# Hybrid encoder layer on eight cores: the front rewritten with channels on partitions, projection and mixing in one block

## What was changed

`stage_a` and `stage_mix` give way to one function, `stage_front`, with a single block in which each engine's instructions of the projection are followed by those of the mixing.

- The host hands the frames over transposed (`x_ctx` [32, 128, 16, 128], channels on partitions), w_in cut in chunks of [128, 16, 128], the cached keys transposed (`ckT`), and takes the new keys transposed (`k_pT`, `k_sT`).
- The sum of squares of a frame is a matmul with a matrix of ones over 16 chunks, and the normed frames `hT` come in tiles of 512 columns. Nothing is transposed on TensorE any more.
- Keys and queries come out with the head's channels on partitions (weights stationary, 512 or 384 frames moving); their norm is square (ScalarE), ones-matmul, logarithm and exponential (ScalarE), scaling (VectorE). Values come out with frames on partitions, from `hT` read at a step of two columns.
- All queries are projected at the end of the projection, from the own frames kept in SBUF (`hown`, which replaces `h_keep`); w_in's key chunks are overwritten by the query chunks.
- In the mixing the keys and values of a head have one buffer, in four quarters, in place of two buffers; the two query halves are taken in the order (1, 0); the convolution's matmuls begin at unit 0, up to 7 for each unit in place of 8; its weights go through four single buffers. Keys are read at a step of two columns.
- The sample's cached keys go straight into the score matmuls; the first two key and the first five value loads are issued 24 units ahead (before, the values at the sample part's start and behind the convolution).

```diff
-    din("x_ctx", [4096, D]); din("x_smp", [64, D]); din("ck", [4096, 1024]); din("cv", [4096, 1024])
-    din("w_in", [D, 6144])
+    din("x_ctx", [32, 128, 16, 128]); din("x_smp", [128, 16, 64])
+    din("ckT", [16, 128, 8, 256]); din("cvP", [16, 128, 2, 1024])
+    din("w_inc", [48, 128, 16, 128]); din("w_v", [2, 128, 16, 512])
...
+        jobs = [("K", 0, h) for h in range(4)]
+        for h in range(8):
+            jobs.append(("K", 1, h))
+            if h + 4 < 8:
+                jobs.append(("K", 0, h + 4))
+        for t in range(9):
+            if t >= 2:
+                jobs += [("K", t, h) for h in range(8)]
+            for half in range(2):
+                if t < 8:
+                    jobs += [("V", t, (half, q, m)) for q in range(2) for m in range(2)]
+                else:
+                    jobs.append(("V", 8, (half, 0, 0)))
+        jobs += [("Q", ct, h) for h in range(8) for ct in range(3)]
...
+        for it in range(first_smp - 6):
+            fill[it] = min({0: 7, 128: 6, 256: 5, 384: 4}[units[it]['c0']], 1152 - n)
...
+            for h in range(8):                                   # GpSimd: query weights over the key weights
+                pool.wait_ge(s_K, no[at["K", 8, h]] + 1)
+                pool.dma_start(out=wk[h], in_=d["w_inc"][h]).then_inc(s_wq[h], 16)
...
+            def sums(a):                                         # TensorE: sum of squares of a frame
+                n = cols(a)
+                pe.wait_ge(s_xq, a + 1)
+                if a >= 1:
+                    pe.wait_ge(s_lx, a)
+                for k in range(16):
+                    ins = pe.matmul(pX1[:, (a % 4) * 128:(a % 4) * 128 + n], lhsT=onesb[:, :], rhs=xsq[:, k, :n], start=k == 0, stop=k == 15)
+                ins.then_inc(s_ss, 1)
+
+            def key_sums(n, w):                                  # TensorE: over a head's channels
+                pe.wait_ge(s_kq, n + 1)
+                if n >= 2:
+                    pe.wait_ge(s_ln, n - 1)
+                pe.matmul(pN[n % 2][:, :w], lhsT=onesb[:, :], rhs=ksq[n % 2][:, :w], start=True, stop=True).then_inc(s_N, 1)
...
+                if kind == "V":
+                    if n >= 2:
+                        pe.wait_ge(s_ve, n - 1)
+                    out = pV[n % 2]
+                else:
+                    if n >= 3:
+                        pe.wait_ge(s_kn, n - 2)
+                    out = pK[n % 3]
...
+                    for k in range(16):
+                        if k == 8 and pend:
+                            key_sums(*pend.pop(0))
+                        if kind == "K":
+                            ins = pe.matmul(out[:, :w_], lhsT=wk[a][:, k, :], rhs=hT[t % 2][:, k, :w_], start=k == 0, stop=k == 15)
+                        elif kind == "V":
+                            half, q, m = a
+                            R = 128 if t < 8 else 64
+                            lhs = hT[t % 2][:, k, q * 256 + m:q * 256 + m + 255:2] if t < 8 else hT[0][:, k, :64]
+                            ins = pe.matmul(out[:R, :], lhsT=lhs, rhs=wv[half][:, k, :], start=k == 0, stop=k == 15)
...
+            def factor(J):                                       # ScalarE
+                n, w_ = no[J], width(J)
+                act.wait_ge(s_N, n + 1)
+                if n >= 2:
+                    act.wait_ge(s_rk, n - 1)
+                act.activation(out=lnk[n % 2][:, :w_], in_=pN[n % 2][:, :w_], func=AF.Ln, scale=1.0 / 128, bias=EPS).then_inc(s_ln, 1)
+                act.wait_ge(s_ln, n + 1)
+                if n >= 2:
+                    act.wait_ge(s_kn, n - 1)
+                act.activation(out=rk[n % 2][:, :w_], in_=lnk[n % 2][:, :w_], func=AF.Exp, scale=-0.5).then_inc(s_rk, 1)
...
+                for k in range(0, 8) if what == "h0" else range(8, 16):   # VectorE: the normed frames
+                    ins = dve.scalar_tensor_tensor(out=hT[t % 2][:, k, i * 128:i * 128 + n], in0=xs[a % 2][:, k, :n], scalar=g1T[:, k:k + 1],
+                                                   in1=rbx[a % 2][:, :n], op0=ALU.mult, op1=ALU.mult)
...
+        def load_kv(sp, h, q):                                   # SyncE: one buffer, four quarters
+            if h == 0 and q == 3:
+                stored(sp, "kv")
+                sp.wait_ge(s_V, nv)
+            if h > 0:
+                s, P = (1, 4 * q) if q >= 2 else (0, 4 * q)
+                sp.wait_ge(s_O, unit_at[h - 1, s, P] + 1)
...
-                    pe.wait_ge(s_ck[c % 2], 16 * (c // 2 + 1))
-                    if c == 0:
-                        pe.wait_ge(s_co, 24)
-                    if c >= 1:
-                        pe.wait_ge(s_kTs[0], c)
-                        pe.wait_ge(s_kTs[1], c)
-                    for h in range(8):
-                        for m in range(2):
-                            ins = tr(pe, pC[h // 4][:, 2 * (h % 4) + m, :], kst[c % 2][:, m, h * 128:(h + 1) * 128])
-                    ins.then_inc(s_C, 1)
+                    pe.wait_ge(s_ck[c % 2], 16 * (c // 2 + 1))
+                    for m in range(2):
+                        for hh in range(8):
+                            ins = pe.matmul(pS[b][:, m, hh * 64:(hh + 1) * 64], lhsT=kc[c % 2][:, hh, m * 128:(m + 1) * 128],
+                                            rhs=qT[:, hh, 1024:1088], start=hh == 0, stop=hh == 7)
```

More of the change, by code:

```diff
@@ L86, in tr @@
[L86 to L104, removed]
@@ new lines, in stage_front @@
+        jobs += [("Q", ct, h) for h in range(8) for ct in range(3)]
+        NJ = len(jobs)
+        no, nk, nv = [], 0, 0
+        for kind, t, a in jobs:
+            if kind == "V":
+                no.append(nv)
+                nv += 1
+            else:
+                no.append(nk)
+                nk += 1
+        at = {job: J for J, job in enumerate(jobs)}
+        k_last = {t: no[at["K", t, 7]] for t in range(9)}
+        v_last = {t: no[at["V", t, (1, 1, 1) if t < 8 else (1, 0, 0)]] for t in range(9)}
@@ new lines, in stage_front, with width, put @@
+        tile_start = {t: at["K", t, 0] for t in range(9)}
+        q_cols = [[(0, 0, 3)], [(384, 3, 3)], [(768, 6, 2), (1024, None, 1)]]
+        q_span = [(0, 384), (384, 384), (768, 320)]
+        def width(J):
+            kind, t, a = jobs[J]
+            return 512 if t < 8 and kind == "K" else 64 if kind == "K" else q_span[t][1]
+        NP = 33
+        ev = {}
+        def put(J, what, a):
+            ev.setdefault(J, []).append((what, a))
+        for a in range(4):
+            for w_ in ("sq", "ss", "r", "h0", "h1"):
+                put(-1, w_, a)
@@ new lines, in stage_front @@
+        for a in range(4, 8):
+            put(a - 5, "sq", a)
+            for w_ in ("ss", "r", "h0", "h1"):
+                put(a - 4, w_, a)
+        for t in range(2, 9):
+            base, step = (tile_start[t] - 8, 2) if t == 2 else (tile_start[t] - 16, 4)
+            for i in range(4 if t < 8 else 1):
+                a = 4 * t + i
+                put(base + step * i - 1, "sq", a)
+                put(base + step * i, "ss", a)
+                put(base + step * i, "r", a)
+                put(base + step * i + step // 4, "h0", a)
+                put(base + step * i + step // 2, "h1", a)
@@ new lines, in stage_front @@
+        s_V = sem("V"); s_ve = sem("ve"); s_z = sem("z")
+        s_ks = [sem(f"ks{i}") for i in range(4)]; s_ko = [sem(f"ko{i}") for i in range(4)]
+        s_vs = [sem(f"vs{i}") for i in range(4)]; s_vo = [sem(f"vo{i}") for i in range(2)]
+        n_own, n_vst = {}, {}
+        i = 0
+        for kind, t, a in jobs:
+            if kind == "K":
+                n_own[t, a] = i
+                i += 1
+        i = 0
+        v_own = {}
+        for kind, t, a in jobs:
+            if kind == "V":
+                if t == 8 or a[1] == 1:
+                    v_own[t, a] = i
+                    i += 1
@@ L511, in stage_mix @@
+        NVO = i
+        i = 0
+        for kind, t, a in jobs:
+            if kind == "V" and t < 8 and a[2] == 1:
+                n_vst[t, a[0], a[1]] = i
+                i += 1
+        NVS = i
         units, seqs = [], []
         for h in range(8):
-            for s in range(2):
+            for s in (1, 0):
                 top = 8 * s + 7
@@ L525, in stage_mix @@
         last_of = {u['seq']: ui for ui, u in enumerate(units) if u['last']}
+        unit_at = {(u['h'], u['s'], u['P']): ui for ui, u in enumerate(units)}
         def c_of(P):
@@ L556, in stage_mix @@
         s_ps = sem("ps")
[L557 removed]
+        s_wc = [sem(f"wc{i}") for i in range(4)]; s_G = sem("G"); s_c = sem("c32")
         s_u = sem("u"); s_co = sem("co"); s_csq = sem("csq"); s_csum = sem("csum"); s_cs = sem("cs")
@@ L564, in stage_mix, with a_sp, load_x, store_k @@
             release += [(s_c, c + 1), (s_u, c + 1), (s_co, c + 1)]
+        consts = (("g1T", g1T), ("gqT", gqT), ("gkT", gkT), ("onesb", onesb), ("ident", identb), ("negT", negTb), ("negU", negUb),
```

(266 more changed lines are left out.)

1084 lines of the change are left out of this document (397 added, 687 removed).

## What the kernel has to compute

```python
D_MODEL, SEQ, BATCH = 2048, 4096, 2            # prompt; each core owns 1024 of its frames
DEC_BATCH, DEC_SEQ, PAST_LEN = 8, 64, 4096     # one running stream (sample) for each core
N_HEADS, HEAD_DIM, CONV_CH, CONV_WIDTH = 8, 128, 1024, 3

def stick_breaking(q, k, v, q_pos, k_pos):
    z = einsum('bqhd,bkhd->bhqk', q, k) / sqrt(HEAD_DIM)
    mask = k_pos[None, :] < q_pos[:, None]
    log_1mb = where(mask, log_sigmoid(-z), 0.0)
    after = cumsum(log_1mb, axis=3, reverse=True) - log_1mb
    w = where(mask, exp(log_sigmoid(z) + after), 0.0)
    return einsum('bhqk,bkhd->bqhd', w, v)

def hybrid_layer(x, k_past, v_past, conv_past, ...):
    hn = rmsnorm(x, g_norm1)
    q, k, v, gb, gc, hc = split(hn @ w_in)     # six times 1024 columns
    q = rmsnorm(q, g_q); k = rmsnorm(k, g_k)   # over the 128 channels of each head
    o_attn = stick_breaking_blocks(q, concat(k_past, k), concat(v_past, v))
    u = gc * hc
    o_conv = gb * conv3_causal(concat(conv_past, u), conv_w)
    mix = concat([rmsnorm(o_attn, g_attn_out), rmsnorm(o_conv, g_conv_out)])
    x = x + mix @ w_out
    h2 = rmsnorm(x, g_norm2)
    return x + (silu(h2 @ w_gate) * (h2 @ w_up)) @ w_down    # and k, v, new conv state
```

## Where the time went without the edit

| | |
|---|---|
| time, median of 3 | 2410.08 us (2403.95 to 2722.14) |
| the profiled execution's own time | 2407.68 us |
| its span, slowest core (core 7) | 2406.1 us (cores 2380.0 to 2406.1) |
| TensorE busy | 2150.0 us (89%) |
| VectorE, ScalarE, GpSimd busy | 984.7, 797.2, 339.5 us |
| DMA moved | 245.01 MB, mean 102 GB/s |
| HBM read, written | 313.95 MB, 48.05 MB |

### Profiler output for the unedited kernel

The page is one execution under the profiler, slowest core; times in us unless marked ns, Lnnn a source line. Parts: engine busy times, 40 slices in busy tenths (PEclk is TensorE's granted clock), DMA queues, the critical chain, the costliest instruction groups (busy, mean ns, idle before and its releaser), DMA issues. The chain is left out here.

```text
span 2406.1 us, 39296 instructions; the slowest of 8 cores (2380.0 to 2406.1 us)
## 1 busy us (share of the span) xinstructions
PE 2150.0 (89%) x13711; PEld 1254.6 (52%) x13711; DVE 984.7 (41%) x1959; ACT 797.2 (33%) x2027; POOL 339.5 (14%) x406
## 2 busy tenths in 40 slices
PE   2799999999958889888456989999999999999999
PEld 0344444444424445444244646666666666666666
DVE  1234444434346888888444643333333333200000
ACT  1244545445455667676453331111111111000000
POOL 2000000000012434343213420000000000000000
PEclk9899999999989999999778999999999999999999
DMA  9957656767394554430595963334345553155552
GB/s 182 178 97 132 92 117 117 110 101 116 62 156 91 79 72 62 62 62 19 98 167 128 197 167 71 71 72 74 75 75 99 95 95 71 48 125 127 123 127 63
DMA packets 165968, 245.01 MB, mean 102 GB/s; under 512 B 75600, under 2 KB 127568, under 8 KB 159440
## 3 DMA queue, kind: packets, MB, share of 16 engines
q0 software_dynamic: 83904, 119.55, 31.4%
q1 hardware_dynamic: 81872, 122.95, 23.0%
HBM read 313.95 MB, written 48.05 MB: 150 GB/s over the span
## 5 line engine op out<-in xcount | busy, mean ns | idle before, releaser
L430 PE MATMUL pKV<-reg,hnT 128*128 128x512 bf16 (+1 forms) x2112 | 481.9, 388 | 36.9 <-DMA reg<-w_in 36.9
L430 PEld LDWEIGHTS pKV<-reg,hnT 128*128 128x128 bf16 (+1 forms) x2112 | 208.4, 100 | 282.3 <-issue 58.3
L1112 PE MATMUL pA<-hb,wg 128*128 128x364 bf16 (+1 forms) x2112 | 346.0, 317 | 0.3 <-ACT hb L1159 0.3
L1124 PE MATMUL pC<-hb,wu 128*128 128x364 bf16 (+1 forms) x2112 | 346.0, 317 | 0.0
L1140 PE MATMUL pSS<-reg,mix 128*128 128x364 bf16 (+1 forms) x2112 | 324.6, 317 | 0.0
L1112 PEld LDWEIGHTS pA<-hb,wg 128*128 128x128 bf16 x2112 | 206.3, 98 | 118.5 <-issue 0.6
L1124 PEld LDWEIGHTS pC<-hb,wu 128*128 128x128 bf16 x2112 | 206.6, 98 | 117.8
L1140 PEld LDWEIGHTS pSS<-reg,mix 128*128 128x128 bf16 x2112 | 206.6, 98 | 117.9
L1174 ACT ACTIVATE sg<-tg 128x364 f32<-128x364 f32 x132 | 66.6, 505 | 572.2 <-DVE tg L1218 572.2
L783 PE MATMUL pX<-reg,wc 128*128 128x390 bf16 (+1 forms) x1152 | 230.4, 321 | 17.8 <-DMA wc<-w_in 9.8
L374 DVE SCALAR_TENSOR_TENSOR kbf<-pKV,rk,gkb 128x128 bf16<-128x128 f32 (+1 forms) x264 | 74.3, 344 | 266.3 <-ACT rk L297 266.3
(11 more groups left out here) (138 smaller groups left out, 2227.5 us busy)
## 6 DMA issues: line engine op xcount, KB each, us to landing
xb<-x_ctx SPq DMA_DIRECT2D x32, 1024.0 KB, 9.2
wg<-w_gatec POOLq DMA_DIRECT2D x44, 512.0 KB, 5.0
wu<-w_upc POOLq DMA_DIRECT2D x44, 512.0 KB, 7.2
mix<-w_downc POOLq DMA_DIRECT2D x16, 1408.0 KB, 11.5
wc<-w_in POOLq DMA_DIRECT2D x24, 512.0 KB, 14.9
reg<-x_ownT SPq DMA_DIRECT2D x16, 544.0 KB, 6.5
x_keep<-reg SPq DMA_DIRECT2D x16, 544.0 KB, 6.6
hb<-x_keep SPq DMA_DIRECT2D x16, 544.0 KB, 4.5
```

Source lines behind the costliest of these rows:

```text
L430: ins = pe.matmul(pKV[use % 4][:R, :], lhsT=lhs(kc), rhs=w[wi][:, kc, :], start=kc == 0, stop=kc == 15)
L1112: ins = pe.matmul(pA[k % 2][:, :n], lhsT=wg[f % 3][:, kc, :], rhs=hb[:, kc, T0:T0 + n], start=kc == 0, stop=kc == 15)
L1124: ins = pe.matmul(pC[k % 2][:, :n], lhsT=wu[f % 3][:, kc, :], rhs=hb[:, kc, T0:T0 + n], start=kc == 0, stop=kc == 15)
```

## Forecast, written ahead of the run

TensorE in the projection and most of the attention, and waits at the seams, were taken to bound the kernel; 5 + 26 + 22 + 22 + 5 + 12 = 92 us off 2410 gave 2318 us, 8 in 10 between 2265 and 2372.

## Measured

Change in run time: +3.9%.

The changed kernel takes 2500.3 us (median, 2497.22 to 2719.32), the kernel before 2407.04 us in the same comparison. The ratio is 1.0388, 95% interval 1.036 to 1.0415: slower by 3.9%, where 2318 us was forecast. The times near 2720 us are slow executions (in that of the changed kernel the four cores of one die ran at a lower clock); they count in the medians, but ratios and profiles leave them out.

A forecast was written before the change was run, and what follows sets the result against it.

The forecast's parts named there:

- the frames' ones-matmuls: Projection, TensorE work: 528 ones-matmuls of 128 columns come back at about 35 us, against frame transposes (34.6 us) that go.
- The start: Before the first projection matmul and on weights, TensorE idles 27.6 and 36.9 us; the new order gains 5 us.
- Waits for transposes: Projection: TensorE's waits for query norms before their transposes, 26.1 us, go altogether.
- The strongest way to the slow side: TensorE waits 2 us for the norm chain in all 96 jobs, weight reads slower: near 2510 us; slower by over 2%: 0.04.
- Work on TensorE: Some 60 us of frame, key and query transposes go; ones-matmuls (35 us) and head-channel sums (20 us) come: 5 us won.
- The seam between the blocks: Between projection and mixing, and later on convolution weights: with one block the loads run under 24 query jobs, 22 us gained.
- the convolution spread from unit 0: Attention: convolution work spread from unit 0 instead of unit 18 lets it run more evenly, 12 us gained.
- The sample part: TensorE waits 41.6 us for cached keys, bound by transfers; earlier value loads and 256 transposes gone give 22 us.
- The early value loads: Sample part: five value loads go out 24 units earlier, 2.6 MB at 184 GB/s, 14 us gained.
- the removal of the transposes of cached keys: Sample part: 256 transposes gone, counted with the value loads' 14 us in the 22 us taken.

## Afterwards

### Why the prediction was wrong

**The main cause.** The forecast was 92 us faster (2318 us), the result 93 us slower (2500.3 against 2407.04 us). In the changed projection TensorE sums the squares of each frame block just ahead of a job, and ScalarE makes those squares only behind its work on the job before, so neither can run ahead of the other: TensorE stood still 25 times between 140 and 700 us, 77.2 us in all, and behind some of these waits the granted clock fell to 0.50, its level of 1.2 GHz. With nothing changed but the square issued one job earlier from the third tile on the kernel took 2392.67 us in place of 2500.3, 107.6 us less; that is more than the whole loss. TensorE's idle time fell by 78.8 us and its busy time, for the same matmuls, by 26.1. The step of the forecast that failed is the one on the frames' ones-matmuls: it booked them as work alone (35 us for 528, in place of the transposes) and put the wait for their operand at nothing, without a reason. ScalarE had the time (busy 222.41 us of those 560), but the forecast never asked behind what the square stands in ScalarE's order and in front of what the sum stands in TensorE's.

The Trainium skill's page "TensorE: Matmul & The Clock Gate", section "HAM oscillation — how this bites in real kernels", tells of a kernel in which a wait for an operand at every tile makes each next tile start throttled. The trace agrees in part: 1.00 through most of the 2.80 us of waiting that ended at 455.29 us, then 0.50 for some three microseconds of full work, and a mean of 0.93 over 60 us, 1.00 with the waits gone. But not every wait did this here: behind the one that ended at 436.76 us, as long, the clock stayed at 1.00.

**The start.** The forecast gave the start 5 us of gain, by counting frame blocks and megabytes of weights. Measured, TensorE's waits before 140 us came to 66.6 + 31.7 + 5.4 = 103.7 us, where the kernel before had 27.6 + 36.9 = 64.5 us: 39 us lost. The step that failed is that this term left out the small constants. They had stood in a block of their own; now 13 of the 14 were issued behind 2 MB of frames and beside 16 MB of weights (written as 8.4 MB of bf16), and TensorE and VectorE waited for the last. The DMA issues of the first 70 us of the changed kernel (KB each, median us from issue to landing):

```profile
reg<-x_ctx SPq DMA_DIRECT2D x2, 1024.0 KB, 10.5
...
onesbs<-onesb SPq DMA_DIRECT2D x1, 32.0 KB, 22.8
...
cwTs<-cwT SPq DMA_DIRECT2D x1, 12.0 KB, 46.7
scTs<-scT SPq DMA_DIRECT2D x1, 8.0 KB, 45.1
g2Ts<-g2T SPq DMA_DIRECT2D x1, 8.0 KB, 42.1
```

The last constant, of 8 KB, took 42.1 us, four times as long as a megabyte issued before it. Start of issue plus time to landing puts the constants behind the frames at 18.7 us (the first) to 66.4 us (the last), one after another, so part of each one's time is that of those in front of it. With the constants in a block of their own again the kernel took 2475.69 us, 24.6 us less. It is not the full 47 us by which the first sum moves, since the frame loads then share the transfers with the weights: with the constants first ScalarE waited 30.5 us for frames, in the changed kernel 11.6 us. TensorE's waits at the start were then 75.9 us, still 11 more than in the kernel before.

The Trainium skill's page "DMA: Bandwidth & Descriptors", section "Queues, rings and completion order", says that each DMA engine goes round its queues a packet at a time. By that rule a load made of small packets moves little at each turn, beside a queue of large ones. The trace agrees in so far as 1984 of the 4032 packets of the first 70 us were under 512 B, and the small loads landed one after another all through the weights' transfer, the last as it ended; no run separates the two queues.

**The two together.** With the square one job earlier and the constants first the kernel took 2366.44 us, faster than the kernel before by 1.7%, and inside the forecast's range of 2265 to 2372 us, by the upper edge. The two gains add (107.6 + 24.6 us against 133.9). The 48 us that still part it from 2318 lie in the start, as just told, and in the terms below.

**Waits for transposes (26 us forecast).** They went, and the chain of square, ones-matmul, logarithm, exponential and scaling cost TensorE next to nothing in their place: 2.2 and 1.7 us in the last keys and queries. The strongest way to the slow side was put on this chain, 2 us of waiting in each of 96 jobs, with 2510 us as its time. That the time came out near that is a coincidence, as this chain cost nothing there: in the changed kernel's timeline the key jobs follow each other at 3.67 us, that is 17 matmuls of 512 columns without a gap. Nor did reading at a step of two columns cost anything: 853 matmuls of the values (which read so) were busy 202.9 us, 775 of the keys (which don't) 183.9 us, 238 and 237 ns each. But a new wait came at the last keys, 14.8 us in one piece: the scaling there waits for one of the key buffers, whose store (a small one, `k_sT`) was issued beside the queries' weights. That reason is read from the issues (32 KB, 13.1 us to landing) and wasn't tried. With the square one job earlier and the constants first this wait was still there, 15.4 us, so of the 26 us forecast some 11 are left.

**Work on TensorE (5 us).** This term held, where it can be seen: up to the first score TensorE was busy 585.6 us before and 579.7 us with the square one job earlier. In the changed kernel it was 609.5 us, with part of the work at the lower clock.

**The seam between the blocks (22 us) and the convolution spread from unit 0 (12 us).** The waits of 10.7 us for `v_keep` and 9.8 us for convolution weights did go, but for 0.7 us. The first ended with the first score, so it lies in the projection part; the second lies in the attention part, which became shorter by 19.0 us in all (467.8 to 448.8 us). That leaves 9.2 us for the spreading and whatever else changed there, and no run separates them. The waits for the weighted scores, which an even spread should have shortened, stayed: 27.2 + 10.5 us before, 24.9 + 14.6 + 3.1 us after. 34 us were forecast for both, some 29 came (10.0 + 19.0).

**The sample part (22 us).** It gained 14.6 us (112.1 to 97.5). The early value loads account for the whole of it: with these five put back at the part's start the kernel took 14.2 us more, and the part 114.9 us. So the removal of the transposes of cached keys, booked at some 8 us, brought nothing that can be seen. The forecast had itself read that transfers bound this part; the step that failed was to count work under that bound. That the transposes had been hidden behind the loads fits this, but no run puts them back alone.

### What to carry to other kernels

Where engines run in program order, a hand-over between two of them needs slack in both orders: look behind what the producer's instruction stands, in front of what the consumer's, and put the producer one job ahead. An engine that is half idle can still be late each time; here issuing each frame block's square one job earlier was worth 4.3% of the time. Issue what everything waits for, above all small constants, before the megabytes (24.6 us here); and where a part is bound by transfers, price only bytes moved out of it, not work taken away under it.

### What the hardware showed that was not expected

- A load of 8 KB took 42.1 us and one of 12 KB 46.7 us from issue to landing, behind 2 MB of frames and the constants in front of them and beside 16 MB of weights in flight; with nothing beside them, all 14 constants were there by 10.8 us.
- A wait of 2.8 us can be followed by a clock of 0.50, and need not be. The wait that ended at 455.29 us was followed by 0.50 for three microseconds (shown above). The one that ended at 436.76 us, as long, was followed by 1.00:

```profile
436.76 1.05 PE L500 MATMUL bk<-reg,onesbs 128*128 128x128 bf16 x16 [2.80 <-ACT reg L677]
437.65 1.89 PE L544 MATMUL pS<-mix,reg 128*128 128x512 bf16 x8
```

```profile
437.00:438.00 1.00, 1.00 (x17) 0.85 (x15) 0.00 (x0) 0.04 (x1) 0.00 (x0) 1.00 0.95 262
438.00:439.00 1.00, 1.00 (x7) 0.45 (x5) 0.00 (x0) 0.55 (x2) 0.00 (x0) 1.00 0.96 404
```

The sixteen sums and the eight matmuls behind them took 1.05 and 1.89 us here, 1.70 and 2.95 us behind the other wait. So the one wait cost its 2.8 us and the other some 4.5 us; over all 25 it was 107.6 us for 77.2 us of waits.
